# ScalarE's order in a feed-forward block: the fourteenth product's high weights and the second gelu change places

## The edit

In `up_block` the high part of product 13's weights is put ahead of the second gelu on ScalarE. Nothing else differs; no instruction is added or removed.

```diff
                 hi(b, 11)
                 gelu(tag, 0)
                 hi(b, 12)
+                hi(b, 13)
                 gelu(tag, 1)
-                hi(b, 13)
```

## What the kernel has to compute

```python
h = _rmsnorm(x, w['norm_ffn_g'][l])
gu = jnp.einsum('bld,df->blf', h, w['ffn_w_up'][l])
gate, up = gu[..., :D_FF], gu[..., D_FF:]
gate, ffn_buf = _causal_dwconv(gate, st_ffn_conv[l], w['ffn_conv_w'][l], w['ffn_conv_b'][l])
x = x + jnp.einsum('blf,fd->bld', jax.nn.gelu(gate) * up, w['ffn_w_down'][l])
```

## Baseline

| quantity | value |
|---|---|
| median of 3 timed runs | 2827.82 us (2823.33 to 2830.88) |
| span of the profiled execution | 2827.9 us |
| TensorE matmul busy | 2740.2 us (97%) |
| VectorE busy | 1965.8 us (70%) |
| GpSimd busy | 1270.2 us (45%) |
| ScalarE busy | 858.8 us (30%) |
| mean granted TensorE clock | 0.986 of full speed |

### Its profile

How to read it: one execution, slowest core, us unless ns; L and a number is a source line. 1 busy time by engine, 2 the same in 40 slices (tenths; PEclk the granted TensorE clock), 3 DMA queues, 4 the chain that set the end, 5 groups by cost and what they waited for, 6 DMA issues and landing times.

```text
span 2827.9 us, 51809 instructions
## 1 busy us (share of the span) xinstructions
PE 2740.2 (97%) x19158; PEld 2676.5 (95%) x19158; DVE 1965.8 (70%) x2460; ACT 858.8 (30%) x1368; POOL 1270.2 (45%) x732
## 2 busy tenths in 40 slices
PE   9999999989899999999999999998998999999997
PEld 8999999989899999999999999998898999999997
DVE  7658896367877666667846598854588666667777
ACT  4333231124322223223413342311243223233233
POOL 2333233212566566666433333231126566666662
PEclk9999999999999999999999999999999999999998
DMA  4325334410111111111223343344111111111112
GB/s 161 132 68 166 125 102 167 136 55 31 46 54 52 52 45 45 52 52 45 71 83 102 113 135 134 96 171 145 33 37 48 51 45 45 52 52 45 47 58 88
DMA packets 76410, 228.63 MB, mean 81 GB/s; under 512 B 18736, under 2 KB 19888, under 8 KB 75200
## 3 DMA queue, kind: packets, MB, share of 16 engines
q1 hardware_dynamic: 71888, 211.25, 22.7%
q10 hardware_dynamic: 4368, 15.33, 1.7%
HBM read 181.10 MB, written 45.96 MB: 80 GB/s over the span
## 4 chain that ended last, share of the span: by engine, by line
PE 42%; issue 23%; POOL 20%; DVE 10%; DMA 3%; ACT 1%; POOLq 1%; DVEq 0%; SPq 0%; ACTq 0%
POOL sb_w_lo L800 13%; PE ps L897 12%; PE ps L898 11%; PE ps L899 11%; DMA sb_w_raw<-w 2%; POOL sb_w_raw L843 2%; POOL sb_wsum L832 2%; DVE sb_pt L1877 2%; POOL sb_w_raw L839 1%; DVE sb_x L1867 1%; POOL sb_rawx L835 1%; POOL sb_w_raw L835 1%; PE ps L1009 1%; DMA sb_raw<-proj 1%; PE ps L1126 1%
## 5 line engine op out<-in xcount | busy, mean ns | idle before, releaser
L800 POOL TENSOR_TENSOR sb_w_lo<-sb_w_raw,sb_w_hi 128x512 fp32r<-128x512 f32 (+1 forms) x348 | 635.0, 1827 | 505.9 <-ACT sb_w_hi L1682 497.2
L897 PE MATMUL ps<-sb_p_hi,sb_w_hi 128*128 128x258 f32 (+1 forms) x2528 | 732.7, 290 | 25.2 <-POOL sb_w_lo L800 13.1
L899 PE MATMUL ps<-sb_p_hi,sb_w_lo 128*128 128x258 f32 (+1 forms) x2528 | 727.0, 288 | 0.0
L898 PE MATMUL ps<-sb_p_lo,sb_w_hi 128*128 128x258 f32 (+1 forms) x2528 | 726.9, 288 | 0.0
L797 POOL TENSOR_TENSOR sb_w_hi<-sb_w_raw,sb_ones 128x1024 fp32r<-128x1024 f32 (+1 forms) x92 | 180.6, 1963 | 917.2 <-PEq L894 826.2
L897 PE MATMUL ps<-sb_h_hi,sb_w_hi 128*128 128x344 f32 x1632 | 533.8, 327 | 3.5 <-DVE sb_h_lo L1836 1.9
L898 PE MATMUL ps<-sb_h_lo,sb_w_hi 128*128 128x344 f32 x1632 | 523.0, 320 | 0.0
L899 PE MATMUL ps<-sb_h_hi,sb_w_lo 128*128 128x344 f32 x1632 | 521.6, 320 | 0.0
L897 PEld LDWEIGHTS ps<-sb_p_hi,sb_w_hi 128*128 128x128 f32 x2528 | 479.4, 190 | 31.0 <-POOL sb_w_lo L800 19.5
L897 PE MATMUL ps<-sb_y_hi,sb_w_hi 128*128 128x344 f32 x1440 | 479.2, 333 | 24.6 <-DVE sb_x L1867 14.3
L898 PEld LDWEIGHTS ps<-sb_p_lo,sb_w_hi 128*128 128x128 f32 x2528 | 481.0, 190 | 0.0
(11 more groups left out here) (301 smaller groups left out, 3697.8 us busy)
## 6 DMA issues: line engine op xcount, KB each, us to landing
sb_w_raw<-w SPq DMA_DIRECT2D x178, 512.0 KB, 3.6
proj<-sb_ev SPq DMA_DIRECT2D x64, 516.0 KB, 3.0
sb_rawx<-w SPq DMA_DIRECT2D x44, 512.0 KB, 3.5
sb_pt<-proj SPq DMA_DIRECT2D x28, 516.0 KB, 5.0
sb_raw<-proj SPq DMA_DIRECT2D x16, 516.0 KB, 4.4
sb_raw<-proj ACTq DMA_DIRECT2D x16, 516.0 KB, 4.2
sb_ch<-cumT SPq DMA_DIRECT2D x32, 256.0 KB, 3.9
sb_raw<-ssd_state SPq DMA_DIRECT2D x4, 1024.0 KB, 6.3
```

The costliest lines, as they stand in the source:

```text
L800: return nc.gpsimd.tensor_tensor(o, a, h.bitcast(F32), ALU.subtract)
L897: mm(o, wh, ah, start=first, stop=False)
L898: mm(o, wh, al, start=False, stop=False)
L899: return mm(o, wl, ah, start=False, stop=last)
```

## On the chip

About level: a run takes 0.34% less time than it did.

The changed kernel takes 2816.61 us (median of 6 runs, 2814.84 to 2817.94); the kernel before 2825.82 us (6 runs, 2823.33 to 2830.88). The ratio is 0.9966, with a 95% interval of 0.9956 to 0.9977: faster by 9.2 us, the interval being 6.5 to 12.4 us.

What follows compares the result with a forecast made beforehand. TensorE was taken to bound the block, losing about 0.63 us at one stop ahead of product 13; over 20 blocks 12.6 us, taken as about 12 us, giving 2816 us, range 2810 to 2825.

Steps and rivals of the forecast that it cites:

- That TensorE bounds the block and loses time only there: TensorE in the block shown: matmuls start 0.12 us apart, with one stop, ahead of product 13, losing about 0.63 us.
- That the high part of 13 needs nothing but its place in the order: ScalarE: after the change it waits only for product 10, ending near 965; GpSimd's low part then ends about 967.05.
- The sum, 20 stops of 0.63 us, cut to about 12 us for the end blocks: TensorE ahead of product 13: removing the stop in 20 blocks gives 12.6 us, taken as about 12 us.
- The cut for the end blocks: 12.6 us lowered to about 12 us, since each layer's end block may hand its share to another wait.
- The collision with VectorE: GpSimd's moved low part on VectorE's convolution step: convolution, gelu 1 and evictions up to 1.3 us later, with room expected.
- The way to a slower time: Two 1.28 us collisions delay product 13's bank eviction past 970.63: about 0.2 us per block added, about 2832 us; slower 0.07.

Runs made afterwards that it cites:

- the second comparison: Four kernels started from the changed kernel, one with no edit (2816.3 us, ratio 0.9956), timed on one chip beside the kernel before (2826.44 us).

## Review

### Why the prediction came out right, and where its sum was off

**The main cause.** The kernel is faster because TensorE no longer stops ahead of product 13, the last of the fourteen up products of a block. It had stopped for the low weights of that product, which GpSimd made late because ScalarE wrote the high part behind a gelu that was waiting for VectorE. With ScalarE's new order kept, but GpSimd's low part held at its old time, the kernel took 2827.33 us, the time of the kernel before (2826.44 us); the changed kernel beside it took 2816.3 us. With only the weight load behind that low part held back by 4.5 us it stayed at 2814.86 us. So neither ScalarE's order as such nor the earlier load pays, but the moment at which the low weights of 13 are ready. The stops of the kernel before, priced by the starts of the matmuls around them, come to 14.3 us, those left in the changed kernel to 1.5 us; the difference, 12.8 us, is what the feed-forward parts of the two layers, taken from the last wait of each layer's first block to the down projection of its last, shrank by in the traced runs.

**That TensorE bounds the block and loses time only there.** Right for the block that was read. In the changed kernel the matmuls run 0.12 us apart through the start of product 13, and of 23 waits for GpSimd's low part four are left, none of them ahead of product 13. Taken over all 20 blocks that go through the changed code it was too simple: two of them had no stop ahead of product 13, but stopped for an earlier product.

**That the high part of 13 needs nothing but its place in the order.** Right. The prediction had it ready near 965 and the low part near 967.05; the trace has 964.76 and 966.68, in a block that runs about 0.3 us earlier. ScalarE takes its work strictly in order, so one wait for the convolution (3.23 us idle) had held up an instruction that did not depend on it. The Trainium skill, "PSUM — Partial Sum Buffer", section "Engine vs sequencer instructions", says that ScalarE's queue is strict first in, first out; the trace agrees, since the high part of 13 began 0.97 us after the start of gelu 1 when it stood behind it, and straight after the high part of 12 when it stood there.

**The sum, 20 stops of 0.63 us, cut to about 12 us for the end blocks.** Here the count and the size were off, in opposite directions. The stop ahead of product 13 stood in 18 of the 20 blocks, not in 20; in the other two one or two stops of 0.35 to 0.58 us came ahead of earlier products. And one stop cost 0.67 us on average. The 0.63 us had been read between the two starts around one stop, which was longer than most (the 18 have 0.57 us there on average), and it left out what comes behind: the second matmul after the stop also starts late, 0.23 us after the first in place of 0.12. In the block that was read these are the rows behind the stopped matmul, which started at 970.63:

```profile
970.86 0.28 PE L898 MATMUL ps<-sb_p_lo,sb_w_hi 128*128 128x258 f32 x1
970.98 0.28 PE L899 MATMUL ps<-sb_p_hi,sb_w_lo 128*128 128x258 f32 x1
```

So product 13's stops were worth 12.1 us, close to the 12.6 us of the sum because the two errors offset each other, which is luck. The feed-forward parts shrank by 12.8 us, as the three other stops (2.2 us) went too and two new ones (1.5 us) came. The cut for the end blocks was half founded. In the first layer the end block, the last one, of the changed kernel has no stop left. In the second it had two ahead of earlier products, 0.42 and 0.57 us, where the kernel before had one of 0.22 us, and that layer gave back 5.22 us where the first gave 7.56; but when the changed kernel was run again one wait of 0.4 us was left in that layer, in another block, so this changes from run to run.

**The time.** 2816 us was forecast and 2816.61 us measured, but from a base that fell from 2827.82 to 2825.82 us as more runs were added: the gain is 9.2 us by the medians (6.5 to 12.4 us), 10.1 us in the second comparison, against 12 forecast. So the close hit on the time is in part luck. The traced pair gives 12.5 us because the traced run of before, with a span of 2827.9 us, is a long one of its kind: of the 13 runs of before in the second comparison only one has a longer span (2820.3 to 2828.4 us). No shorter run of before was traced. Part of the scatter shows elsewhere, in the traced run of the kernel with the low part held back, whose span is 2820.3 us. There the granted clock was 1.00 (2.4 GHz) behind TensorE's wait of 1.40 and 1.47 us in the first block of each layer, which the change does not touch; in the traced run of before it was 0.50 (1.2 GHz) for the first 2.3 us behind waits of 2.19 and 2.21 us. Without the stops the feed-forward part behind that wait is 1.4 us shorter in each layer (607.5 us against 608.9 us). What sets this apart between runs stays open.

**The collision with VectorE.** Foreseen as up to 1.3 us and as harmless, and no run speaks against either: the convolution step under the moved low part grew by 0.87 us (1.28 to 2.15), and with the low part moved behind the convolution, the step was back at 1.28 us and the kernel took 2815.51 us, against 2816.3 us, a difference inside the scatter of either. The gelu and the evictions behind it had that much room. The Trainium skill, "SBUF — State Buffer", section "Who interferes with whom", says that a VectorE instruction with two SBUF inputs contends with a GpSimd instruction that reads SBUF, and that this contention is an exclusive lock. Read as one waiting for the other's end, the step from 965.62 would have waited for GpSimd's end at 966.68 and then run its 1.28 us, 2.34 us in all; the row shows 2.15, so the trace agrees but for 0.19 us.

**The way to a slower time.** It needed two such collisions of 1.28 us on the eviction that frees product 13's bank. There was one of 0.87 us on the convolution step. That eviction (the VectorE instruction of line 2392) ran from 968.11 to 968.81 in the changed kernel, 0.88 us before product 13 began, and no wait of TensorE ahead of product 13 appeared.

### What to carry to other kernels

When the bounding engine stops for a short time at the same place in every turn of a loop, follow the wait back through each engine's own order: the last link may be an instruction that is ready and stands behind one that waits. Here moving it forward into idle time of ScalarE cost TensorE nothing, but look at what the engine it releases will now run beside. Count the stops over all turns, and price each by the starts of the matmuls around it, not by the idle time of one row.

### What the runs showed of the hardware that was not expected

A stop of TensorE cost more than its idle time: mean idle 0.41 us in the 18 stops ahead of product 13, mean delay 0.67 us each. In one block of the kernel before the timeline gives 0.47 us idle, the two starts around it lie 0.63 us further apart than the usual 0.12 us, and the next start comes another 0.11 us late. Summed in this way over all the stops, the delays give the 12.8 us by which the feed-forward parts of the traced runs shrank.

A small instruction of VectorE paid as much for an overlap with GpSimd as a large one. In the kernel before, GpSimd's low part of product 12 ran from 964.48 to 965.76, and the convolution's step on 8 columns, which takes 0.23 us alone, took 1.06 us under it:

```profile
964.73 1.06 DVE L2429 SCALAR_TENSOR_TENSOR sb_fpt<-sb_par,sb_fpt 128x8 f32<-128x8 f32 x1 [0.15 <-DVE sb_fpt L2426]
```

It had 1.03 us of GpSimd's instruction left and paid 0.83 us; the step on 1024 columns in the changed kernel had 1.06 us left and paid 0.87 us. In these two overlaps the price goes by what is left of GpSimd's instruction, less 0.2 us, and not by the size of VectorE's.
